# Row-wise norm sums behind both layers, a grouped start of V, output turned before its factors, and wide sample rows

## The diff under test

The norms behind FFN 1 and FFN 2 (numbers 1 and 3) take their sums with the squares as the stationary operand and one column of ones as the moving one: each sum lands with a token per partition, 128x1, and root and reciprocal work on 128x4. Behind FFN 1 the reciprocals are spread back by transposes of a broadcast column. GpSimd no longer adds the squares there; VectorE adds three per half inside the last down round, and the rest go into the sums directly. V's token tiles 0 to 3 are computed as one group, k outermost, then tiles 4 and 5. Behind FFN 2 the blocks are scaled by the gain, turned, and only then multiplied by the reciprocal (now one scalar per partition) and shifted, in one VectorE instruction. The sample rows' two matmuls of 256 columns become one of 512.

```diff
-TAIL_SQUARES = ([(0, k, False) for k in range(4)] + [(1, k, False) for k in range(4)]
-                + [(0, 4, False), ...])
+TAIL_SQUARES = ([(c, k, False) for k in range(KH) for c in range(2)]
+                + [(0, 4, True), (0, 6, True), (1, 5, True), (1, 7, True), ...])
...
             load_pieces(0)
-            add_squares(1)
...
+            def row_sums(i, c, srcs, opens, ends):
+                cols = STAT_COLS[c]
+                for n, src in enumerate(srcs):
+                    for b in range(cols.stop - cols.start):
+                        last = nc.tensor.matmul(bank[STAT[c]][:, cols.start + b:cols.start + b + 1],
+                                                src[:, b * P:(b + 1) * P], ones[:, 0:1],
+                                                ...)
+            def spread(i, c):
+                pe.wait_ge(rstd_ready, 3 * i + c + 1)
+                for b in range(4 if c < 2 else 1):
+                    ...
+                    last = nc.tensor.transpose(bank[STAT[c]][:, place:place + P],
+                                               nrst[:, col:col + 1].broadcast_to([P, P]), ident[:, :])
...
             def root(i, c):
+                if i % 2 == 1:
+                    nc.scalar.activation(nstd[:, NORM_COLS[c]], bank[STAT[c]][:, STAT_COLS[c]], ACT.Sqrt,
+                                         scale=1.0 / D, bias=epst[:, 0:1]).then_inc(std_ready, 1)
+                    return
...
             def reciprocal(i, c):
+                if i % 2 == 1:
+                    nc.vector.reciprocal(nrst[:, NORM_COLS[c]], nstd[:, NORM_COLS[c]]).then_inc(rstd_ready, 1)
+                    return
...  # last down round, TensorE
+                        early_sums(2 * f + 1, 0)
                     loaded(O_B22)
                     tile(S4[0], O_B22, Z[0], False, True)
+                    if rho == DOWN - 1:
+                        late_sums(2 * f + 1, 0)
                     tile(S4[1], O_B22, Z[1], False, True)
...  # V
-            for half in range(2):
-                for t in range(NT):
-                    ...
-                    for k in range(KT):
-                        ...
+            spread(1, 0)
+            pe.wait_ge(x_written, XW_FFN1 - 3)
+            for k in range(KT):
+                pe.wait_ge(xn_lo_ready, k + 1)
+                if k % 2 == 0:
+                    pe.wait_ge(w_lo_ready, U_V + k // 2 + 1)
+                for t in range(4):
+                    v_step(0, t, k)
+                if k == 3:
+                    early_sums(1, 1)
+                    late_sums(1, 1)
+                elif k == 5:
+                    spread(1, 1)
+            sample_sums(1)
...  # sample rows
-                        nc.tensor.matmul(out, hi(k), u_hi[:, pair, cols], ...)
+                        w_hi_, w_lo_ = u_hi[:, 0:4, cols], u_lo[:, 0:4, cols]
+                        nc.tensor.matmul(out, hi(k), w_hi_, ...)
...
-                    samples_in(g, h=0, m=0); samples_in(g, 0, 1)
+                    samples_in(g, 0)
...  # output, ScalarE and VectorE
+            def scaled(c, k):
+                wait_residual(3, c, k)
+                blk_ = x2[:, k, c * PH:(c + 1) * PH]
+                nc.scalar.activation(blk_, blk_, ACT.Identity, scale=prompt_scalar(SCALEF, k)).then_inc(y_scaled, 1)
...
-            def out_rows(t):
-                dve.wait_ge(y_turned, 2 * t + 2)
-                nc.vector.tensor_copy(yrow[:, t, HALF:D], bank[(2 * t + 1) % BANKS][:, :]).then_inc(yrow_dve, 1)
+            def out_rows(t, b):
+                ...
+                nc.vector.scalar_tensor_tensor(yrow[:, t, cols], bank[YBANK[m % 6]][:, :], nrst[:, t:t + 1],
+                                               shift_rows[:, cols], ALU.mult, ALU.add).then_inc(yrow_dve, 1)
...  # a spill of x before V
-                if q == 1:
+                if q == 3:
                     sp.wait_ge(x_written, XW_FFN1)
                     spill2(slice(KH, KT), slice(0, SEQ), x_spilled_late)
```

More of the change, by code:

```diff
@@ L1084, in root, with normalised @@
                                          scale=1.0 / D, bias=epst[:, 0:1]).then_inc(std_ready, 1)
[L1086 to L1090, removed]
-                for k in range(KT):
[L1092 to L1102, removed]
-            def out_rows(t):
-                act.wait_ge(y_turned, 2 * t + 1)
-                nc.scalar.activation(yrow[:, t, 0:HALF], bank[(2 * t) % BANKS][:, :], ACT.Copy).then_inc(yrow_act, 1)
+            def normalised(c, k):
+                act.wait_ge(t_ready, c * KT + k + 1)
+                nc.scalar.activation(xn_hi[:, k, c * PH:(c + 1) * PH], tbuf[:, k % 2, :], ACT.Identity,
+                                     bias=prompt_scalar(SHIFTM, k)).then_inc(xn_hi_ready, 1)
             def first_units(f):
@@ L1296, in down @@
                     unit_hi(act, f, g, 9)
+                    if not more:
+                        nc.scalar.activation(nstd[:, 12:13], epst[:, 0:1], ACT.Sqrt)
+                        squares(2 * f + 1, 0, 2)
                     unit_hi(act, f, g, 10)
                     unit_hi(act, f, g, 11)
+                    if not more:
+                        squares(2 * f + 1, 2, 4)
                     unit_hi(act, f, g, 12)
                     unit_hi(act, f, g, 13)
+                    if not more:
+                        squares(2 * f + 1, 4, 6)
                     if rho == 0:
@@ L1309, in down @@
                     unit_hi(act, f, g, 15)
+                    if f == 1 and rho == 0:
+                        for b in range(2):
+                            act.wait_ge(shift_turned, b + 1)
+                            nc.scalar.activation(shift_rows[:, b * HALF:(b + 1) * HALF], bank[7][:, :], ACT.Copy)\
+                              .then_inc(shift_copied, 1)
                     if not more:
-                        squares(2 * f + 1, 0, 8)
+                        squares(2 * f + 1, 6, 8)
+                        if f == 1:
+                            for k in range(KH):
+                                scaled(0, k)
                     if rho >= DOWN - 2:
@@ L1321, in down @@
                         unit_hi(act, f, g + 1, 4)
+                    else:
+                        squares(2 * f + 1, 8, 10)
                     snap_down(2, 1, E_P7[1], 8)
@@ L1352, in tail_of @@
[L1352 to L1357, removed]
+                if f == 1:
+                    squares(i, 10, 12)
+                    scaled(1, 0)
+                    scaled(1, 1)
+                    squares(i, 12, 14)
+                    for k in range(KH, KT):
+                        scaled(0, k)
+                    root(i, 0)
+                    scaled(1, 2)
+                    scaled(1, 3)
+                    squares(i, 14, 16)
+                    squares_of_samples(i)
+                    root(i, 1)
+                    for k in range(KH, KT):
+                        scaled(1, k)
+                    for b in range(2):
+                        act.wait_ge(rows_turned, 3 + b)
+                        nc.scalar.activation(tailrow[:, b * HALF:(b + 1) * HALF], bank[(2, 5)[b]][0:TAIL, :], ACT.Copy)\
+                          .then_inc(tail_ready, 1)
+                    root(i, 2)
+                    for b in range(2):
+                        act.wait_ge(y_turned, 8 + b + 1)
+                        nc.scalar.activation(yrow[:, NT - 1, b * HALF:(b + 1) * HALF], bank[YBANK[(8 + b) % 6]][:, :],
+                                             ACT.Copy).then_inc(yrow_act, 1)
+                    return
@@ new lines, in tail_of @@
+                v_split(0, E_K1[1])
+                squares(i, 10, 14)
+                root(i, 0)
+                v_split(1, E_P4[1])
+                act.wait_ge(ffn_mm, done(f, ALL - 1, EVENTS))
+                for k in range(KT):
+                    normalised(0, k)
+                    if k == 1:
+                        squares(i, 14, 15)
+                    elif k == 2:
+                        v_split(2, E_K1[1])
+                    elif k == 3:
+                        squares(i, 15, 16)
+                    elif k == 4:
+                        root(i, 1)
+                    elif k == 5:
+                        v_split(3, E_P4[1])
+                    elif k == 6:
+                        squares_of_samples(i)
@@ L1359, in v_split @@
+                for k in range(KT):
+                    normalised(1, k)
+                    if k == 1:
+                        root(i, 2)
+                act.wait_ge(xs_step, 6)
+                nc.scalar.activation(xn_hi[:, :, SEQ:TOK], n_sqs[1][:, :, :], ACT.Copy).then_inc(xn_hi_ready, 1)
+                v_split(4, E_P7[1])
+                v_split(5, E_P3[1])
             def v_split(n, event):
@@ L1899, in down @@
                     unit_lo(dve, f, g, 11)
+                    if not more:
+                        add_squares(2 * f + 1, 2, 4)
                     unit_lo(dve, f, g, 12)
                     unit_lo(dve, f, g, 13)
+                    if not more:
```

(168 more changed lines are left out.)

241 lines of the change are left out of this document (109 added, 132 removed).

## The computation

```
x = x + 0.5 * gate1 * swiglu(modulate(rms(x, g_ffn1)), w_ffn1_*)       # FFN 1
m = mixer(modulate(rms(x, g_mix), shift, scale), w_in, ...)             # its V part comes first
x = x + gate_m * (m @ w_out)
x = x + 0.5 * gate2 * swiglu(modulate(rms(x, g_ffn2)), w_ffn2_*)       # FFN 2
y = modulate(rms(x, g_final), shift_f, scale_f)
rms(x, g)         = x * rsqrt(mean(x * x, over 1024 features) + 1e-6) * g
modulate(x, s, c) = x * (1 + c) + s
# x_prompt: 1024 tokens; x_sample: 8 x 16 = 128 tokens; d_model 1024, d_ff 2816, all float32
```

## Where the time went without the edit

| what | value |
|---|---|
| median of 3 runs | 2582.8 us (2582.54 to 2583.96) |
| the profiled execution's own time | 2580.92 us |
| its span in the profile | 2579.2 us |
| TensorE busy | 2426.5 us, 94% of the span |
| VectorE, ScalarE, GpSimd busy | 65%, 41%, 8% |
| chain that ended last | TensorE 69%, VectorE 16%, DMA 5%, issue 4%, ScalarE 3% |
| VectorE scalar_tensor_tensor, 128x512 (line 1889) | 745 ns mean |
| ScalarE Identity from tbuf, 128x512 (lines 1098, 1101) | 722 and 721 ns median |
| GpSimd add of squares, 128x512 (line 968) | 1427 ns mean, 51 of them |
| matmuls of sample rows (lines 2391, 2393, 2395), 256 columns | 3 x 352 in the up rounds, 3 x 176 in the down rounds |
| start of the last matmul of FFN 2's down product | 2532.74 us |

### One profiled run, no edit

One profiled execution on the slowest core, in us unless ns is written; L12 is line 12 of the kernel. 1 busy time (PEld: TensorE's weight loads), 2 busy tenths in 40 slices (PEclk: granted clock), 3 DMA queues, 4 the chain that ended last, 5 costly groups with the idle time before them and its releaser, 6 DMA issues.

```text
span 2579.2 us, 33343 instructions
## 1 busy us (share of the span) xinstructions
PE 2426.5 (94%) x12144; PEld 2065.1 (80%) x12144; DVE 1688.2 (65%) x2635; ACT 1058.8 (41%) x1818; POOL 202.4 (8%) x223
## 2 busy tenths in 40 slices
PE   7899999999999969999999998978999999989995
PEld 3578777787788747999999998967788788878884
DVE  4967666766566774666666666159666767666666
ACT  3544444444333442443334434125444444433334
POOL 3000000100000110010011110110000000000002
PEclk9999999999999989999999999988999999999998
DMA  9245544556865432312222223122554543496531
GB/s 360 75 144 168 184 151 151 173 172 219 316 224 210 161 102 73 130 47 61 61 61 61 61 61 134 44 106 80 180 162 149 177 149 115 166 339 257 220 131 76
DMA packets 245125, 381.11 MB, mean 148 GB/s; under 512 B 16641, under 2 KB 158137, under 8 KB 243462
## 3 DMA queue, kind: packets, MB, share of 16 engines
q1 hardware_dynamic: 232302, 345.15, 38.6%
q0 software_dynamic: 10240, 33.56, 4.6%
q10 hardware_dynamic: 2456, 0.75, 0.1%
HBM read 262.93 MB, written 116.47 MB: 147 GB/s over the span
## 4 chain that ended last, share of the span: by engine, by line
PE 69%; DVE 16%; DMA 5%; issue 4%; ACT 3%; POOL 1%; SPq 1%; DVEq 0%; ACTq 0%; POOLq 0%
PE bank L466 20%; PE bank L467 20%; PE bank L468 20%; DMA h_dram<-stage_lo 3%; DVE u_lo L543 3%; PE bank L2395 2%; PE bank L2393 2%; PE bank L2391 2%; POOL acc L968 1%; DVE stage_lo L1717 1%; DVE wraw L570 1%; DVE ada_lo L1732 1%; PE bank L2411 1%; DVE h L1725 1%; PE bank L2413 1%
## 5 line engine op out<-in xcount | busy, mean ns | idle before, releaser
L466 PE MATMUL bank<-ops,u_hi 128*128 128x512 f32 x1232 | 489.0, 397 | 22.9 <-ACT g L1142 12.1
L543 DVE TENSOR_TENSOR u_lo<-wraw,u_hi 128x512 fp32r<-128x512 f32 (+2 forms) x532 | 318.8, 616 | 291.1 <-ACT u_hi L537 289.7
L467 PE MATMUL bank<-ops,u_hi 128*128 128x512 f32 x1232 | 485.5, 394 | 0.0
L468 PE MATMUL bank<-ops,u_lo 128*128 128x512 f32 x1232 | 483.3, 392 | 0.0
L466 PE MATMUL bank<-xn_hi,w_hi 128*128 128x384 f32 x1152 | 388.1, 337 | 15.7 <-DVE xn_lo L2230 9.7
L537 ACT ACTIVATE u_hi<-wraw 128x512 fp32r<-128x512 f32 (+2 forms) x532 | 291.5, 567 | 248.8 <-PE bank L468 181.5
L467 PE MATMUL bank<-xn_lo,w_hi 128*128 128x384 f32 x1152 | 385.9, 335 | 0.0
L468 PE MATMUL bank<-xn_hi,w_lo 128*128 128x384 f32 x1152 | 385.8, 335 | 0.0
L466 PEld LDWEIGHTS bank<-ops,u_hi 128*128 128x128 f32 x1232 | 234.7, 191 | 85.2 <-ACT g L1142 13.3
L468 PEld LDWEIGHTS bank<-ops,u_lo 128*128 128x128 f32 x1232 | 234.0, 190 | 50.5
L467 PEld LDWEIGHTS bank<-ops,u_hi 128*128 128x128 f32 x1232 | 234.8, 191 | 47.4
(11 more groups left out here) (287 smaller groups left out, 4419.2 us busy)
## 6 DMA issues: line engine op xcount, KB each, us to landing
h_dram<-stage_hi SPq DMA_DIRECT2D x154, 256.0 KB, 2.4
h_dram<-stage_lo SPq DMA_DIRECT2D x154, 256.0 KB, 2.7
ada_raw<-in_w_ada POOLq DMA_DIRECT2D x96, 256.0 KB, 3.3
raw<-in_w_in SPq DMA_DIRECT2D x48, 512.0 KB, 4.7
wraw<-in_w_ffn_gate SPq DMA_DIRECT2D x44, 512.0 KB, 3.9
wraw<-in_w_ffn_up SPq DMA_DIRECT2D x44, 512.0 KB, 5.0
wraw<-in_w_ffn_down SPq DMA_DIRECT2D x48, 384.0 KB, 4.3
x<-x_dram SPq DMA_DIRECT2D x6, 2304.0 KB, 11.8
```

The source lines that it names most:

```text
L466: nc.tensor.matmul(out, hi, mov_hi, start=first, stop=False, skip_group_check=True)
L467: nc.tensor.matmul(out, hi, mov_lo, start=False, stop=False, skip_group_check=True)
L468: return nc.tensor.matmul(out, lo, mov_hi, start=False, stop=last, skip_group_check=True)
L543: nc.vector.tensor_tensor(unit(u_lo, u, n), unit_source(u, n), unit(u_hi, u, n).bitcast(F32), ALU.subtract).then_inc(u_lo_ready, 1)
```

## A guess before measuring

TensorE was taken to bound the FFN rounds, and the norm the stretch behind each FFN. Savings of 20 behind FFN 1, 13 behind FFN 2 and 6 for sample rows, less 2, gave 37 us: 2546 us, between 2532 and 2562.

## Timing with the edit

Run time stayed within half a per cent, down by 0.41%.

| | before | after |
|---|---|---|
| median | 2582.67 us (6 runs, 2580.59 to 2583.96) | 2572.51 us (6 runs, 2568.45 to 2574.91) |
| ratio, 95% interval | | 0.9959 [0.9950, 0.9969] |
| profiled execution, its span | 2580.92, 2579.2 us | 2574.91, 2573.2 us |

The account below looks back on a forecast made before the run.

Parts of the forecast that it names:

- V should start about 5 us behind the last down matmul: Behind FFN 1: only the spread and one block's VectorE, ScalarE, VectorE pass (0.75 + 0.72 + 0.75 us) stay before V.
- I charge 5 us for the new sums and the spread, and 3 us for a low clock: Behind FFN 1: costs set against 33 us lost there, the low clock coming after the gap.
- Four tiles at once keep TensorE fed: In V: a block costs VectorE 1.5 us and feeds 12 matmuls, 2.7 us, so TensorE does not run dry.
- The saving behind FFN 1: Between FFN 1's last down matmul and steady V: 33 - 5 - 5 - 3 = 20 us saved.
- The last copy falls near 2560: Tail behind FFN 2: last output copy moves from 2572.94 to near 2560, VectorE alone carrying the tail; saved 13 us.
- the term of 6 us for waits: Tail behind FFN 2: VectorE waits 6 us for scaled blocks, on top of 18 us of its own work.
- the 2536 that were assumed: Tail behind FFN 2: the first root was put at 2536, with VectorE's 18 us of work behind it.
- Sample rows: 6 us: Sample rows' matmuls, 512 columns instead of two of 256: 0.008 us for each of 792 pairs, 6 us saved on TensorE's path.
- Two more us in the last rounds and for the shift: Last down rounds and turned shift: six VectorE adds, more squares and the shift cost 2 us in all.

## Afterwards

### Why the prediction was wrong

**What the change is worth, by part.** The kernel went from 2582.67 to 2572.51 us. The main cause of the shortfall against the forecast 2546 us is the price of the new one-column sums (the norms' sums over partitions, with the squares as the stationary operand and one column of ones as the moving one): with three of every five sources of each half left out, and seven of the samples' eight, the kernel took 2548.8 us, 23.7 less, and the traces put some 19 us of it in the stages in which the sums stand. The second is a wait that the new order of V, the first product of the mixer, brings forward: with V's first three tiles evicted early into a buffer of their own it took 2564.8 us, 7.8 less. Both together gave 2541.3 us, 31.2 less, so they are separate and add up. That is 4.7 us below the forecast, but it does not close the account: that kernel leaves most of the sums out, for which the forecast had charged time, and some of the time stands in rounds of FFN 2 whose code is the same.

**"V should start about 5 us behind the last down matmul": right.** It starts 4.0 us behind it (906.09 to 910.06). The GpSimd adds, the wide root and the 3.35 us reciprocal no longer stand between FFN 1 and V.

**"I charge 5 us for the new sums and the spread, and 3 us for a low clock": the step that failed.** The sums behind FFN 1 are 48 products of one column, 96 entries in the trace. Sixteen entries pass in 1.68 us at the full clock (0.105 us each) and in 3.27 at the lower one (0.20 each, between 900.54 and 903.81 us), so a product of one column costs 0.21 to 0.41 us: at the full clock nearly as much as a 512-column fp32r matmul, 0.228. The prediction had no row of such a product and no count of them. TensorE was held 2.6, 3.3, 4.4 and 1.7 us by them, 12.0 in all, where 5 had to hold the spread too. What comes on top is the clock. In V's first nine tiles 29 matmuls ran at 0.43 us instead of 0.228, some 6 us (19 before the change). And where the granted clock fell in a last down round, the FFN's matmuls next to the sums paid for it: with the full sums such a round took 28.7 to 32.2 us in seven cases (28.7 to 29.1 in the four that kept the full clock), with short ones 26.4 in all five, and 27.1 before the change. With the sums cut short behind FFN 1 alone the kernel took 2557.7 us, 14.8 less than the changed one; the prediction had charged 8 us for all of it.

The Trainium skill, "TensorE: Matmul & The Clock Gate", section "LDWEIGHTS (loading the stationary operand)", puts a weight load at its columns divided by 1.2, in ns, whatever the rows; for 128 columns that is an estimate of 107 ns. The trace agrees at the full clock, 0.105 us an entry; at the lower clock it shows 0.20 to 0.21, and there the measurement decides.

The Trainium skill, "TensorEngine Tiling (Array Packing)", section "Instruction Overhead", says that a free dimension of 1 has the same latency as one of 60. No run here has a product of 60 columns. What the trace shows is that the one-column entries go at the pace of their weight loads: 16 loads took 1.87 us and their 16 matmuls 1.93.

**"Four tiles at once keep TensorE fed": right for the blocks, but it stopped the count too early.** Between the sums TensorE runs through the first four tiles and through tiles 4 and 5. But there are six banks to sum tiles in, tile 6 needs the first one back, and V's evictions overwrite the residual stream, so they cannot start before the samples' norm has read it, and stand behind two weight splits and a table load besides. TensorE idles 8.7 us (until 961.74) and restarts at 0.43 us a matmul. The forecast had no term for this wait. Before the change tile 6 came at 973.07, when the first eviction (962.47) had long begun. The saving behind FFN 1 was forecast at 20 us; the traces show 9.6 from FFN 1's last product to the end of V's first nine tiles, and 4.5 with the last down round counted in, where 5.0 us of sums and low clock went.

**"The last copy falls near 2560", 13 us saved behind FFN 2: the mechanism right, the term of 6 us for waits mis-sized.** VectorE's own work in the tail was 18 us, as priced (16 half tiles at 0.66 us from start to start, where 14 at 0.78 were counted: two errors that cancel), and it could begin at 2532.5, earlier than the 2536 that were assumed. But it waited 18.6 us there where 6 were charged. 13.2 of them (6.3 and 6.9 at one go) were for transposes that stood behind sums on TensorE, 5.3 and 6.6 us of sums at a granted clock of 0.50; the other 5.4 were not behind the long sums, 3.0 of them behind VectorE's own work on the samples. So the last copy started at 2569.3. From the last product's start to the end the tail went from 46.5 to 39.9 us, and to 35.4 with the sums cut short: 6.6 us gained, 4.5 lost to sums. The low clock in the tail is not the sums' work: with short sums it was as low, behind a pause of 3.1 us (8 entries in 1.75 us).

**"Sample rows: 6 us": the total near, its working not.** With nothing but these rows changed the kernel went from 2582.4 to 2577.1 us, 5.3 less. The working charged 0.008 us for each of 792 pairs; the traces show up to 0.36 us in an up round of 24 pairs, 0.015 each, and nothing in the down rounds, which have a third of the pairs. That the total came out is in part luck.

**"Two more us in the last rounds and for the shift": about right for the shift.** The turned shift waited 4.9 us in FFN 2's first down round, but that round took only 0.8 us more, since the kernel before waited there for a load.

**What stays open.** In the second FFN's up rounds the profiled execution of the changed kernel lost 5.0 us of its lead. Where it did, ScalarE waited longer for a store of its staging buffer, as here at 1853 us, where most rounds have 1.7 to 1.9:

```profile
1853.15 0.63 ACT L1161 ACTIVATE stage_hi<-g 128x512 fp32r<-128x512 f32 x1 [3.84 <-DMA h_dram<-stage_lo]
```

The code of these rounds is the same in all these kernels, and what makes the store late was not tried. The three traces with full sums behind FFN 1 have the late store in the third and seventh rounds, the three with short ones in the fifth; so the sums may move it, which is not shown. With early evictions and short sums each alone the lost time in these rounds differs by some us, so 23.7 and 7.8 are not exact to better than that. How the sums, the pauses around them and the clock hang together was not varied apart. A kernel that only moved the samples' spread ahead and two weight splits back shortened the eviction wait from 8.7 to 5.5 us, but its times spread from 2558.5 to 2574.5 us and settle nothing.

### What to carry to other kernels

Price a sum over partitions by its weight loads, not by its columns. Turning 512 columns into one saves next to nothing on TensorE when the squares become the stationary operand: at a granted clock of 0.50 one float32 product of 512 columns took 1.72 us in the kernel before (at 2537.56), and the four products of one column that replace it take 1.64. And 48 of them cost 12 us of TensorE, and at times the clock of their neighbours. Add the sources up elsewhere first, or keep the number of loads small; here two sources instead of five kept the last down round at full clock in five cases of five, five sources in four of seven. And when a group of tiles is pulled forward, follow the first bank that has to come back: what its eviction overwrites, and who reads that last, sets the new end.

### What was not expected of the hardware

TensorE's clock fell from 2.4 to 1.2 GHz while the profile has it 100% busy: between 895 and 905 us it worked without a pause, but 24 and then 16 of its entries were matmuls of one column, and the granted clock went from 0.96 to 0.50; with 8 and 8 such entries, and real idle time between them, it stayed at 1.00. Whether and where it falls varies for the same code: FFN 1's last down round took 32.1 us in one trace of the full sums and 29.1 in two others, at a granted clock of 1.00, and FFN 2's took 28.7, 28.7, 30.3 and 32.2.

A pair of matmuls of 256 columns takes 0.008 us more than one of 512 (18 of the former took 2.13 us, 18 of the latter 4.11). Times 792 pairs this is 6 us, and 5.3 were measured; but the rounds did not follow the count one by one, so such a sum of small differences gives the size and not the place.
